# The residual ahead of the pooling: squares summed by TensorE, slice by slice

### Which function is being tuned?

```python
h = h + rms_norm_2(y, post_norm_g[0])          # y: output of the attention layer
hn = rms_norm_2(h, pre_norm_g[1])              # h * rsqrt(mean(h*h, axis=-1) + 1e-6) * g
y = pool_mixer(hn, pool_w_in, pool_w_group, pool_scale, pool_w_out)   # begins with hn @ pool_w_in
```

### What was edited?

The sum of the squares over the slices, and over the partitions, is made by TensorE. `units_together` takes a function `beside` and calls it after the nine products of a slice. The new `pin(k)` waits for the square of slice k, multiplies it by the matrix of ones (float32, 128x272) and adds the product up in bank TB: the first of sixteen starts the sum, the last ends it. Each of the first fifteen frees the buffer of squares (`s_add`), the sixteenth tells ScalarE that the mean is there (`s_mean`). `root` reads TB instead of XB. VectorE's `add` is gone, with its copy and 15 additions, and so is `PIN_TICKS` with the product of ones by `ssum`. The count of `s_add` falls by one, so `ADD["z2"]` is 126.

```diff
@@
             def units_together(bs, k0, parts, start, stop, ready, beside=None):
...
                         if k == KU - 1:
                             mm.then_inc(s_unit, 1)
+                    if beside is not None:
+                        beside(k0 + k)
                 for _ in bs:
                     tick()
@@
-            def pin():
-                for _ in range(PIN_TICKS):
-                    yield
-                mean("pin", L, last=ADD["pin"] + 16)
-
-            spawn(pin())
-            gemm_lead(full, lambda m: (s_p1, m + 1), lambda k: e.wait_ge(s_al, 32 + k + 1), joint=(3, 3))
+            def pin(k):
+                if k == 0:
+                    opened(tb)
+                e.wait_ge(s_sq, SQ["pin"] + k + 1)
+                e.matmul(TB[:, 0:L], ones[:, :], sqr[k % 2][:, :], start=(k == 0),
+                         stop=(k == 15)).then_inc(s_add if k < 15 else s_mean, 1)
+
+            gemm_lead(full, lambda m: (s_p1, m + 1), lambda k: e.wait_ge(s_al, 32 + k + 1), joint=(3, 3),
+                      beside=pin)
@@
-                root(rown, L)
+                root(rown, L, total=TB)
@@
-            def add(k):
-                e.wait_ge(s_sq, SQ["pin"] + k + 1)
-                if k == 0:
-                    e.wait_ge(s_mean, MEAN["pin"])
-                    e.tensor_copy(ssum[:, :], sqr[k % 2][:, :]).then_inc(s_add, 1)
-                else:
-                    e.wait_ge(s_add, ADD["pin"] + k)
-                    e.tensor_tensor(ssum[:, :], ssum[:, :], sqr[k % 2][:, :], ALU.add).then_inc(s_add, 1)
-
@@
                         low(k - 1)
-                        add(k - 1)
...
                 low(15)
-                add(15)
```

More of the change, by code:

```diff
@@ L61 @@
 SQ = dict(sgv=0, cv=8, n2=16, s=32, on=64, z=80, pin=96, z2=112)
-ADD = dict(sgv_m=0, sgv=8, cv_m=16, cv=24, n2=32, s=48, on=80, z=96, pin=111, z2=127)
+ADD = dict(sgv_m=0, sgv=8, cv_m=16, cv=24, n2=32, s=48, on=80, z=96, pin=111, z2=126)
 MEAN = dict(x=0, ctx=1, sgv_m=2, sgv=3, cv_m=4, cv=5, n2=6, s1=7, s2=8, on=9, z=17, pin=18, z2=19)
@@ L70 @@
 ROW = dict(x=0, ctx=1, sgv_m=2, sgv=3, cv_m=4, cv=5, s1=6, on=7, z=15, z2=16)
-SGU_TICKS, PIN_TICKS = 7, 6
+SGU_TICKS = 7
 def conv_steps(t):
@@ L637, in gemm, with units_together @@
                 b.free = free
-            def units_together(bs, k0, parts, start, stop, ready):
+            def units_together(bs, k0, parts, start, stop, ready, beside=None):
                 nonlocal unit_at
@@ L660, in units_together, with gemm_lead @@
                             mm.then_inc(s_unit, 1)
+                    if beside is not None:
+                        beside(k0 + k)
                 for _ in bs:
                     tick()
-            def gemm_lead(parts, frees, ready, out=None, joint=(0, 0)):
+            def gemm_lead(parts, frees, ready, out=None, joint=(0, 0), beside=None):
                 nonlocal tile_at
@@ L674, in gemm_lead @@
                                 opened(b)
-                        units_together(bs[:joint[i]], KU * i, parts, i == 0, i == 1, ready)
+                        units_together(bs[:joint[i]], KU * i, parts, i == 0, i == 1, ready, beside)
                     for m, b in enumerate(bs):
@@ L1164, in square, with root @@
                 n_sq += 1
-            def root(row, n, free=None, count=2048):
+            def root(row, n, free=None, count=2048, total=XB):
                 nonlocal n_root
@@ L1171, in root @@
                 e.wait_ge(s_mean, n_root + 1)
-                e.activation(row[:, 0:n], XB[:, 0:n], ACT.Sqrt, bias=eps,
+                e.activation(row[:, 0:n], total[:, 0:n], ACT.Sqrt, bias=eps,
                              scale=2048.0 / count).then_inc(s_root, 1)
```

### What does the profiler show before the change?

How to read it: one execution, slowest core, us unless ns; L and a number is a source line. 1 busy time by engine, 2 the same in 40 slices (tenths; PEclk the granted TensorE clock), 3 DMA queues, 4 the chain that set the end, 5 groups by cost and what they waited for, 6 DMA issues and landing times.

```text
span 2708.0 us, 51305 instructions
## 1 busy us (share of the span) xinstructions
PE 2660.6 (98%) x21419; PEld 2530.8 (93%) x21419; DVE 1907.8 (70%) x2869; ACT 1275.1 (47%) x1852; POOL 151.5 (6%) x162
## 2 busy tenths in 40 slices
PE   7999999999999999999999999999999999989998
PEld 4599977899999999999999999999999999989997
DVE  6766689889898788898555555577656665477564
ACT  5522344455446445554443544564444444554453
POOL 0000001100014000100000000030000000100000
PEclk9999999999999999999999999999999999999999
DMA  8766765465556788778555555664544444535564
GB/s 313 288 222 227 236 192 177 137 205 181 196 185 194 245 288 272 238 255 291 197 194 194 197 193 195 197 194 149 163 133 164 148 156 141 182 124 188 188 194 129
DMA packets 163990, 539.01 MB, mean 199 GB/s; under 512 B 31024, under 2 KB 35120, under 8 KB 163632
## 3 DMA queue, kind: packets, MB, share of 16 engines
q1 hardware_dynamic: 163760, 535.73, 59.8%
HBM read 533.57 MB, written 2.10 MB: 198 GB/s over the span
## 4 chain that ended last, share of the span: by engine, by line
PE 90%; DVE 5%; DMA 2%; ACT 1%; issue 1%; SPq 1%; DVEq 0%; POOL 0%; ACTq 0%
PE ps L593 81%; DVE split L1769 2%; PE ps L843 1%; DMA raw<-in_w_ff 1%; PE ps L862 1%; DMA raw<-in_w_mod 1%; PE ps L788 1%; PE ps L776 1%; PE ps L851 1%; PE ps L1024 0%; ACT split L1143 0%; PE ps L1046 0%; PE ps L1047 0%; SPq L512 0%; PE ps L691 0%
## 5 line engine op out<-in xcount | busy, mean ns | idle before, releaser
L593 PE MATMUL ps<-AH,split 128*128 128x256 f32 (+2 forms) x7081 | 1342.4, 283 | 3.4 <-DVE split L1769 2.4
L1143 ACT ACTIVATE split<-raw 128x1024 fp32r<-128x1024 f32 x856 | 901.8, 1058 | 869.5 <-PE ps L593 442.3
L1769 DVE TENSOR_TENSOR split<-raw,split 128x1024 fp32r<-128x1024 f32 x856 | 1040.4, 1227 | 214.2 <-ACT split L1143 212.8
L593 PEld LDWEIGHTS ps<-AH,split 128*128 128x128 f32 x7081 | 1117.6, 188 | 38.1 <-issue 29.2
L593 PE MATMUL ps<-AL,split 128*128 128x256 f32 (+2 forms) x3536 | 996.1, 282 | 0.0
L593 PEld LDWEIGHTS ps<-AL,split 128*128 128x128 f32 x3536 | 665.2, 188 | 2.0
L593 PE MATMUL ps<-YH,split 128*128 128x256 f32 (+1 forms) x3029 | 529.7, 279 | 0.1
L593 PEld LDWEIGHTS ps<-YH,split 128*128 128x128 f32 x3029 | 461.0, 188 | 2.9 <-DVE split L1769 0.7
L593 PE MATMUL ps<-YL,split 128*128 128x256 f32 (+1 forms) x1512 | 421.1, 279 | 0.0
L593 PE MATMUL ps<-NH,split 128*128 128x256 f32 (+1 forms) x1794 | 308.0, 277 | 1.2 <-DVE split L1769 0.8
L593 PEld LDWEIGHTS ps<-YL,split 128*128 128x128 f32 x1512 | 284.1, 188 | 0.6
(11 more groups left out here) (275 smaller groups left out, 2220.3 us busy)
## 6 DMA issues: line engine op xcount, KB each, us to landing
raw<-in_w_ff SPq DMA_DIRECT2D x256, 512.0 KB, 4.2
raw<-in_w_in SPq DMA_DIRECT2D x208, 512.0 KB, 4.2
raw<-in_w_mod SPq DMA_DIRECT2D x192, 512.0 KB, 4.9
raw<-in_w_ain SPq DMA_DIRECT2D x128, 512.0 KB, 3.6
raw<-in_w_pin SPq DMA_DIRECT2D x64, 512.0 KB, 3.6
raw<-in_w_o SPq DMA_DIRECT2D x32, 512.0 KB, 4.7
raw<-in_w_aout SPq DMA_DIRECT2D x32, 512.0 KB, 3.6
raw<-in_w_pout SPq DMA_DIRECT2D x32, 512.0 KB, 3.6
```

Source lines behind the costliest of these rows:

```text
L593: return e.matmul(b.ap[:, o], w[k][r, :], x[r, :], start=start and first, stop=stop and last, skip_group_check=many)
L1143: e.activation(placed(u, 0), as_placed(u, raws[raw_at[i]]), ACT.Copy).then_inc(s_hi, 1)
L1769: e.tensor_tensor(placed(u, 1), as_placed(u, raws[raw_at[i]]), placed(u, 0).bitcast(F32), ALU.subtract).then_inc(s_lo, 1)
```

### What were the times without the change?

| | |
|---|---|
| Median of three runs | 2711.47 us |
| The profiled execution | 2709.77 us, of it span 2708.0 us |
| TensorE busy | 2660.6 us (98%) |
| VectorE busy | 1907.8 us (70%) |
| ScalarE busy | 1275.1 us (47%) |
| GpSimd busy | 151.5 us (6%) |
| Mean granted TensorE clock | 0.994 of full |

### What was predicted before the run?

VectorE was taken to set the pace of slices 2 to 7, TensorE after the change. Resuming 1.1 us later plus 3.3 us in slices 8 to 15 made +4.4 us on a median of 2711.47: 2715.9 us, range 2712.5 to 2718.9.

### Did it help?

Change in run time: +0.16%.

| | before | after |
|---|---|---|
| Median of 16 runs | 2711.22 us | 2715.76 us |
| Lowest and highest | 2706.9, 2715.2 | 2711.2, 2721.8 |
| The profiled execution, its span | 2709.77, 2708.0 | 2721.81, 2720.0 |
| VectorE busy | 1907.8 us | 1901.7 us |
| TensorE busy | 2660.6 us | 2670.4 us |

The ratio is 1.0016, with a 95% interval of 1.0010 to 1.0023, so the change costs 2.7 to 6.2 us. The forecast was 4.4 us more and a median of 2715.9 us. The two profiles lie 12.0 us apart, more than that, and have to be taken apart first.

What follows compares the result with a forecast made beforehand.

Steps and rivals of the forecast that it cites:

- rival C: A sum product costs more between products with other weights, 0.62 us: +6.9 us, 2718.4 us, chance 0.17.
- D: Rival: the sum product is cheap; at one slot of 0.125 us, -1.1 us, 2710.4 us; chance 0.06.
- F: Rival: the products wait for squares, so that the engines take turns; no size given, chance 0.03.
- Rival E: VectorE's relief from the copy and adds arrives whole: -5.2 us, 2706.3 us, chance 0.02.
- Link 1: Slices 0 to 7: TensorE's slices take 1.60 us with the sum product, so they end 2.0 us later.
- Link 2: The idle time for VectorE's split: TensorE resumes 1.1 us later, Link 1 included; the wait shrinks from 2.81 to 2.0 us.
- Link 3: Slices 8 to 15: eight sum products of 0.47 us come in and one old product goes, +3.3 us.
- Behind the root: From the complete sum through root and first output tile to TensorE's resumption: unchanged, 4.06 us.
- The ring of squares: Waits for the two buffers of squares: 1.5 us needed, 3.2 us available, so no TensorE stall, priced at nothing.
- The second low stretch of the clock: 1.2 GHz behind the idle time ahead of slices 8 to 15, costing 1.5 us; the forecast kept it.
- A: The forecast itself: both low stretches of the clock remain, +4.4 us, 2715.9 us, chance 0.45.
- B: Rival: the second low stretch goes because the idle time is only 2.0 us: +2.9 us, 2714.4 us, chance 0.27.

Runs made afterwards that it cites:

- twice: The changed kernel with each product of squares issued twice and the root halving the sum: 2718.9 us in one run.
- twin: The changed kernel with an operation of the removed add's size kept on VectorE behind each low part: 2715.0 us in one run.
- again: The changed kernel as it is, profiled once more: 2717.0 us in one run.
- aspl: The changed kernel with ScalarE's two splits ahead of the square of slice 9, not behind it: 2714.2 us, ratio 1.0017 to the kernel before.
- ring4: The changed kernel with four buffers of squares instead of two: 2710.2 us in one run.
- slot: The changed kernel with ones and squares in float32r instead of float32: 2710.9 us, ratio 0.9997 to the kernel before.

### Why the forecast held, point by point

- *The price of a product, 0.47 us.* Measured 0.46 (twice), and 1.58 to 1.60 us from one to the next beside 1.13 of a slice. Taking it from the distance of starts, not from the records' 0.62 us, was right, and the slower rival C and the cheap one, D, fall with it. TensorE never waits for a square, so F falls too.
- *The bound changes from VectorE to TensorE.* It did; VectorE waits 0.39 us in a slice, and giving it its adds back costs 0.70 us, not 5.5 (twin). Rival E falls.
- *Link 1, slices 0 to 7, +2.0.* Tile 3's second product started 12.41 us into the stage before and 14.64 after: +2.2. At the low clock the first product of squares cost 0.9 us (from its start at 2397.32 to that of the second product behind it at 2398.45, less one slot of 0.23), as forecast. But the sum counted slice 1 at the full clock, and the low clock reached 0.7 us into it, which costs 0.3; seven slices of a little under 1.60 us give some of it back.
- *Link 2, +1.1.* The resumption moved from 19.26 to 20.77, +1.5. From square 9 to the resumption are 6.06 us, where 6.04 were forecast, so the miss of 0.4 us lies ahead of square 9: 0.2 is link 1's, the other 0.2 the hand-over. The forecast let square 9 start when the product of slice 7 had used its 0.47 us; it started 0.65 us behind that product's start (2409.85 and 2409.20), when the product's records of 0.62 us had ended. Price of the slot and end of the record are different times: the first moves TensorE, the second releases ScalarE. The wait is 2.09, forecast 2.0.
- *Link 3, +3.3.* From the resumption to the root 13.60 us, before 10.31: +3.3. Forecast 13.6.
- *Behind the root* 4.03 us against 4.04. In sum the stage grew by 4.8 us in the first profile of the changed kernel and by 5.4 in the second (again), where 4.4 were forecast. The medians differ by 4.5: that this matches the forecast to 0.1 us is in part luck.
- *The ring of squares, priced at nothing.* For TensorE that is so, it never waits for a square. But I missed what the ring and the order on ScalarE hide between them: square 9 holds up the two splits behind it, for 1.2 us of wait by the order alone (aspl) and 1.5 with the loose ring (ring4). This did not move the forecast, which took the order as it stood; it is what my expectation for ring4 mis-sized, at 0.8 us.
- *The second low stretch of the clock (A or B).* I gave 0.45 to its staying and 0.27 to its going. It stayed in both profiles of the changed kernel (after, again). Behind the same 2.09 us of idle time it did not come in twice and slot. Behind 2.8 us it came in both (before, twin), behind 0.9 us or less, or none, in none of six. So 2.09 us went either way, though not within one kernel, and what decides it was not tried. In how many of the 16 timed runs it stayed is not shown, since a time alone does not tell it: the interval of the ratio, 2.7 to 6.2 us, holds B's 2.9 as well as A's 4.4. The choice of A over B was a bet, 0.45 against 0.27, and part of the agreement is luck.
- *What VectorE is spared, and the other bank,* brought and cost nothing behind the stage: 286.4 to 286.6 us in every profile.

### What carries over to other kernels?

Take the price of a float32 product from the distance of starts, with and without it, next to the products between which it will stand: here 0.46 us, where a float32r product has 0.125. Moving 0.35 us of VectorE to TensorE made the stage 4.8 us longer in float32 and 1.9 us shorter in float32r (slot), and the latter is too little to show in 11 timed runs. If another engine waits for such a product, count to the end of its record, not of its slot. Before unloading an engine, ask how much of what it is spared lies ahead of something that another engine waits for: here 0.7 of 5.5 us. And look for splits, loads or stores that stand in a queue behind an operation with a later wait; reordering two of VectorE's took 2.1 us off the stage before the change and 2.3 us after it.

### What was not expected of the hardware?

After the same idle time of 2.7 us at the start of the stage, the clock stayed low for 3.1 to 6.2 us in the twelve profiles, and for 3.7 and 5.2 us in the two profiles of one program (after, again), whose stages differ by 0.7 us for it. After 2.09 us of idle time it fell in two of four profiles, worth 1.5 us more. The start of the program, where the DMA share is 0.97 to 0.98, scatters more: the stage begins 5.5 us earlier in again than in after, the same program, and 8.5 us between the earliest and the latest of all. Why it does was not tried.
